# Later weight casts, two buffers for head outputs and an output projection one slot earlier, in a two-layer bidirectional mixer

### Which function is being tuned?

```python
def hgrn_gate(z, lb):
    f = lb + (1.0 - lb) * jax.nn.sigmoid(z)
    logf = jnp.log(jnp.maximum(f, GATE_FLOOR))
    k = (1.0 - lb) * jax.nn.sigmoid(-z)
    return heads(logf, H_A), heads(k, H_A)

def token_mixers(h, p, s0_h, s0_r, pos):
    proj = h @ p["w_in"]
    qa, zf, zb, ia, ga, qb, kb, vb, gb = jnp.split(proj, IN_OFFSETS, axis=-1)
    lg_f, k_f = hgrn_gate(zf, p["lb"][0])
    lg_b, k_b = hgrn_gate(zb, p["lb"][1])
    o_a, S_a = bidirectional_scan(heads(silu(qa)), k_f, k_b, heads(ia), lg_f, lg_b, s0_h)
    o_a = head_norm(o_a, p["hgrn_norm"], center=False) * silu(ga)
    ...            # four retention heads: the same scan with a scalar decay
    return jnp.concatenate([o_a, o_b], axis=-1) @ p["w_out"], S_a, S_b

def layer(x, cond, s0_h, s0_r, pos, p):      # run for both groups, DEPTH = 2
    mod = silu(cond) @ p["ada_w"] + p["ada_b"]
    sh_m, sc_m, g_m, sh_f, sc_f, g_f = split(mod, 6)
    h = rmsnorm(x, p["norm_mix"]) * (1.0 + sc_m) + sh_m
    y, S_a, S_b = token_mixers(h, p, s0_h, s0_r, pos)
    x = x + g_m * y
    h = rmsnorm(x, p["norm_ffn"]) * (1.0 + sc_f) + sh_f
    gate, up = split(h @ p["w_up"], 2)
    return x + g_f * ((silu(gate) * up) @ p["w_down"]), S_a, S_b
```

### Which lines change?

It has five parts. The casts of a layer begin in slot 6 in place of slot 2, and end in slot 37. Head outputs alternate between two buffers (the second lies in half of a tile that held keys), each with semaphores of its own. Item 35, the last head of the first block, is written straight into the input tile of the output projection. That projection comes before slot 44 in place of after it; its input tile is loaded in slot 41, without the part for the last head, and only its last matmul of a group waits for item 35. GpSimd's operation for the keys is gone: ScalarE takes the exponential over all 529 columns of the running sums, the boundary columns too, and the gated key is the difference of two neighbouring exponentials, where it was the product of key and exponential.

```diff
-                if 2 <= t < 34:
-                    cast_piece(l, t - 2)
+                if 6 <= t < 38:
+                    cast_piece(l, t - 6)
...
-    steps += [("slot", 44), ("out", 0), ("norm2", 0), ("slot", 45), ("up", 0, 0, 2), ("sum", 45), ("up", 0, 2, 4),
+    steps += [("out", 0), ("slot", 44), ("norm2", 0), ("slot", 45), ("up", 0, 0, 2), ("sum", 45), ("up", 0, 2, 4),
...
-            def project(w, src, key, nk=KC):
+            def project(w, src, key, nk=KC, last=None):
                 po = wait_bank(key)
                 for kc in range(nk):
+                    if kc == nk - 1 and last is not None:
+                        pw.wait_ge(s["oc"], C("oc", last))
...
-        och = sb("och_s", [128, TB], BF16)
+        och = [sb("och_s", [128, TB], BF16)]
...
-        KK = [rsn[d][:, :] for d in range(2)]
+        och += [rsn[1][:, 0:TB // 2].bitcast(BF16)]
...
-                if (l, j) in prev_o:
-                    n = stored(prev_o[(l, j)])
-                    vw.wait_ge(s[n], 16 * C(n, prev_o[(l, j)]))
+                p = prev_o.get(prev_o.get((l, j)))
+                if p is not None and p[1] == DIRECT:
+                    p = prev_o[prev_o[p]]
+                if p is not None:
+                    vw.wait_ge(s[stored(p)], 16 * C(stored(p), p))
...
-                ve.scalar_tensor_tensor(out=och[:, :], in0=pO[:, :], scalar=par[:, g0:g0 + 1], in1=sgg[:, :],
+                ve.scalar_tensor_tensor(out=oc[:, 7, :] if j == DIRECT else och[j % 2][:, :], in0=pO[:, :], scalar=par[:, g0:g0 + 1], in1=sgg[:, :],
...
-                ac.activation(out=BB[d], in_=BB[d], func=AF.Exp, scale=-1.0).then_inc(s["en"], 1)
+                ac.activation(out=BX[d][:, 0:529], in_=BX[d][:, 0:529], func=AF.Exp, scale=-1.0).then_inc(s["en"], 1)
...
-                    gw_.wait_ge(s["k"], C("k", (l, j, d)))
                     gw_.wait_ge(s["en"], C("en", (l, j, d)))
-                    po.tensor_tensor(out=c3(blk(Km[d], b)), in0=c3(KK[d]), in1=BB[d], op=ALU.mult).then_inc(s["Km"], 1)
-
-            def keys(l, t, dd):
...
-                    po.tensor_scalar(out=KK[d], in0=SG[d], scalar1=sm(O_NOML + o_), scalar2=sm(O_OML + o_),
-                                     op0=ALU.mult, op1=ALU.add).then_inc(s["k"], 1)
+                    po.tensor_tensor(out=c3(blk(Km[d], b)), in0=BB[d], in1=BP[d], op=ALU.subtract).then_inc(s["Km"], 1)
...
+                        if t == 41:
+                            load_oc(l, 0)
                         if t == 42:
                             load_x(l, 0)
                             loads_up_to(ahead + 4)
...
-                        if t == 43:
-                            load_oc(l, 0)
```

More of the change, by code:

```diff
@@ L40 @@
 C_M33 = 0
[L41 to L44, removed]
+C_HF = 266
+C_HB = 394
+C_Q = 522
+NCST = 524
 A_DP = 0
@@ L56 @@
 O_OML = 224
-O_NOML = 240
 O_THR = 256
@@ L70 @@
 NITEM = 40
+DIRECT = 35
 ADA_TILES = (48, 32)
@@ L557, in count_events @@
                         for d in range(2):
-                            for s in ("cl", "ln", "k"):
+                            for s in ("cl", "ln"):
                                 C.add(s, (l, w.proj, d))
@@ L603, in count_events @@
                     C.add("oc", (l, w.end))
-                    C.add("oc_out" if t < 45 else "oc_late", (l, w.end))
+                    if w.end != DIRECT:
+                        C.add("oc_%s%d" % ("out" if t < 45 else "late", w.end % 2), (l, w.end))
             elif st[0] == "n1":
@@ L718, in build_program @@
         EP = [rhf(22560 + d * 4164, TB) for d in range(2)]
-        LNF = [rhf(21504 + d * 4164, 528).rearrange("p (h x) -> p h x", h=2) for d in range(2)]
+        LNF = [rhf(21504 + d * 4164, 528) for d in range(2)]
         LNT = [rhf(21504 + d * 4164, 528).rearrange("p (h c t) -> p c h t", h=2, t=33) for d in range(2)]
@@ L725, in build_program @@
         BB = [BX[d][:, 1:529].rearrange("p (h c t) -> p c h t", h=2, t=33)[:, :, :, 0:32] for d in range(2)]
+        BP = [BX[d][:, 2 * d:2 * d + 528].rearrange("p (h c t) -> p c h t", h=2, t=33)[:, :, :, 0:32] for d in range(2)]
         BE = [rhf(23584 + d * 4166, 592).rearrange("p (k x) -> p x k", k=2)[:, 0:264:33, :] for d in range(2)]
@@ L776, in build_program @@
         sq16 = [sb("sq16_%d_s" % i, [128, TB], BF16)[:, :] for i in range(2)]
-        sqn1 = [sqh[:, :], sqn[1], och[:, :], KT[3][:, :, :].rearrange("p a b -> p (a b)")]
+        sqn1 = [sqh[:, :], sqn[1], och[0][:, :], KT[3][:, :, :].rearrange("p a b -> p (a b)")]
         par = sb("par_s", [128, NPAR], F32)
@@ L925, in head_outputs_before, with stored @@
             return None
-        def stored(item_key):
-            return "oc_out" if C.has("oc_out", item_key) else "oc_late"
+        def stored(k):
+            n = "oc_out%d" % (k[1] % 2)
+            return n if C.has(n, k) else "oc_late%d" % (k[1] % 2)
         def values_before(l, j):
@@ L1392, in slot @@
                     rotate(l, t, "q")
-            pw.wait_ge(setup_dve, 11)
+            pw.wait_ge(setup_dve, 10)
             for kc in range(KC):
@@ L1409, in tensor_program @@
                                 w = next_load()
-                            project(w_tile(w, f % 2), oc, ("out", l, i, f))
+                            project(w_tile(w, f % 2), oc, ("out", l, i, f), last=(l, DIRECT) if i == 0 else None)
                             if f >= 2:
@@ L1478, in root @@
                     aw.wait_ge(s["nt"], C("nt", (prev_norm[key], KC - 1)))
-                if key[0] == "n2":
-                    aw.wait_ge(s["Km"], C("Km", (key[1], 34, 1)))
+                if key[0] == "nn" and key[2] == 0:
+                    k = (key[1], NITEM - 1)
+                    aw.wait_ge(s[stored(k)], 16 * C(stored(k), k))
                 if key == ("nn", 0, NBLK - 1):
@@ L1578, in gate_logits @@
                 if p is not None:
-                    aw.wait_ge(s["k"], C("k", p + (d,)))
+                    aw.wait_ge(s["ln"], C("ln", p + (d,)))
                 if j % 5 == 0:
@@ L1590, in ret_copy @@
                 if i == 0:
-                    aw.wait_ge(s["k"], C("k", (l, j - 1, 1)))
+                    aw.wait_ge(s["ln"], C("ln", (l, j - 1, 1)))
                 elif ORDER1[l][i - 1] > 0:
@@ L2172, in gate_sums @@
                     vw.wait_ge(s["Km"], C("Km", prev_hgrn[(l, j)] + (d,)))
-                ones = cs(C_M33, 264)
-                first, second = LNF[d][:, 0, :], LNF[d][:, 1, :]
-                sum1, sum2 = BX[d][:, 0:264], BX[d][:, 265:529]
+                ones, ones1 = cs(C_M33, 264), cs(C_M33, 265)
                 if d == 0:
-                    late_ln, late, early_ln, early = second, sum2, rev(first), rev(sum1)
-                else:
-                    late_ln, late, early_ln, early = rev(first), rev(sum1), second, sum2
+                    late_ln, late = LNF[d][:, 263:528], BX[d][:, 264:529]
+                    early_ln, early = rev(LNF[d][:, 0:264]), rev(BX[d][:, 0:264])
+                else:
+                    late_ln, late = rev(LNF[d][:, 0:265]), rev(BX[d][:, 0:265])
+                    early_ln, early = LNF[d][:, 264:528], BX[d][:, 265:529]
                 if part == 0:
-                    mine(ve.tensor_tensor_scan(out=late, data0=ones, data1=late_ln, initial=0.0, op0=ALU.mult, op1=ALU.add))
+                    mine(ve.tensor_tensor_scan(out=late, data0=ones1, data1=late_ln, initial=0.0, op0=ALU.mult, op1=ALU.add))
                     return
@@ L2565, in vector_program @@
             vw.wait_ge(setup_dve, 8)
-            ve.tensor_scalar(out=sm(O_NOML, 16), in0=sm(O_OML, 16), scalar1=-1.0, scalar2=None,
-                             op0=ALU.mult).then_inc(setup_dve, 1)
             mine(ve.tensor_scalar(out=sm(O_THR, 16), in0=sm(O_OML, 16), scalar1=1e-30, scalar2=None, op0=ALU.max))
@@ L2574, in vector_program @@
             ve.tensor_tensor(out=sm(O_THR, 16), in0=sm(O_THR, 16), in1=sm(O_A, 16), op=ALU.mult).then_inc(setup_dve, 1)
-            vw.wait_ge(setup_dve, 11)
+            vw.wait_ge(setup_dve, 10)
             for kc in range(1, KC, 2):
@@ L2856, in slot @@
                     state_copies(l, t, 2)
-                    keys(l, t, 0)
                     decay_sums(l, t, 3)
@@ L2860, in slot @@
                     gated_keys(l, t, 1)
-                    keys(l, t, 1)
                     decay_sums(l, t, 2)
@@ L3012, in store_output @@
                 gw_.wait_ge(s["oc"], C("oc", (l, j)))
-                po.dma_start(out=oc_d[l, ORDER2[l][i], :, kind * 4 + h, :], in_=och[:, :]).then_inc(s["oc_late"], 16)
+                po.dma_start(out=oc_d[l, ORDER2[l][i], :, kind * 4 + h, :], in_=och[j % 2][:, :]).then_inc(s["oc_late%d" % (j % 2)], 16)
             first_casts()
-            gw_.wait_ge(setup_dve, 11)
+            gw_.wait_ge(setup_dve, 10)
             gw_.wait_ge(s["x_in%d" % x_buffer(-1, 1)], 16)
@@ L3141, in load_oc @@
                     sw.wait_ge(s["pj_dve"], C("pj_dve", ("rq",) + [k for k in roped if k[0] <= l][-1]))
-                n = stored((l, 35 + i))
```

(15 more changed lines are left out.)

### What does the profiler show before the change?

The page is one execution under the profiler, slowest core; times in us unless marked ns, Lnnn a source line. Parts: engine busy times, 40 slices in busy tenths (PEclk is TensorE's granted clock), DMA queues, the critical chain, the costliest instruction groups (busy, mean ns, idle before and its releaser), DMA issues.

```text
span 2605.8 us, 48553 instructions; the slowest of 8 cores (2579.0 to 2605.8 us)
## 1 busy us (share of the span) xinstructions
PE 2257.4 (87%) x15852; PEld 1174.5 (45%) x15852; DVE 1396.5 (54%) x2728; ACT 1285.2 (49%) x2112; POOL 833.8 (32%) x938
## 2 busy tenths in 40 slices
PE   2469788978599999999996979788869999999997
PEld 1235455545244444444444545545534444444443
DVE  3567888788414343434227888787852434243422
ACT  4657767687424333333327686767763323232321
POOL 0257868686210000000006687867631000000000
PEclk9689999999799999999999999999989999999999
DMA  8666564854565566665636747476136565655463
GB/s 246 128 98 113 102 117 84 142 94 83 150 194 177 178 204 189 196 190 155 184 100 122 121 83 125 83 134 105 45 126 212 176 188 192 198 190 179 153 186 121
DMA packets 139222, 381.81 MB, mean 147 GB/s; under 512 B 12576, under 2 KB 34592, under 8 KB 136544
## 3 DMA queue, kind: packets, MB, share of 16 engines
q1 hardware_dynamic: 111040, 299.25, 37.3%
q0 software_dynamic: 27936, 79.44, 20.4%
HBM read 421.64 MB, written 74.45 MB: 190 GB/s over the span
## 4 chain that ended last, share of the span: by engine, by line
PE 65%; DVE 9%; ACT 8%; issue 8%; DMA 7%; POOL 2%; SPq 0%; DVEq 0%; ACTq 0%; POOLq 0%
PE pj L1005 58%; DVE u_s L2116 3%; PE pj L1047 2%; DMA rr_s<-xT 2%; DMA o_cat<-och_s 2%; DMA rh_s<-ada_w 2%; ACT hT_s L1502 1%; DVE och_s L2197 1%; PE pO L1161 1%; ACT rh_s L1661 1%; POOL sgg_s L2823 1%; DMA tn_s<-ada_w 1%; PE pO L1150 1%; DVE rh_s L2183 1%; DVE am_s L2524 1%
## 5 line engine op out<-in xcount | busy, mean ns | idle before, releaser
L1005 PE MATMUL pj<-hT_s,rh_s 128*128 128x512 bf16 x3520 | 769.7, 381 | 16.3 <-ACT hT_s L1502 9.8
L1005 PEld LDWEIGHTS pj<-hT_s,rh_s 128*128 128x128 bf16 x3520 | 345.2, 98 | 435.9 <-issue 25.9
L2621 DVE TENSOR_TENSOR rh_s<-pj,u_s 128x512 bf16<-128x512 f32 x220 | 152.2, 692 | 566.9 <-PE pj L1005 502.1
L1005 PE MATMUL pj<-rh_s 128*128 128x512 bf16 x1760 | 382.8, 379 | 1.9 <-DVE rh_s L2621 1.9
L1960 ACT ACTIVATE u_s<-pj 128x512 f32<-128x512 f32 x220 | 130.8, 594 | 464.1 <-PE pj L1005 463.9
L1005 PEld LDWEIGHTS pj<-rh_s 128*128 128x128 bf16 x1760 | 172.1, 98 | 210.0 <-issue 2.8
L2116 DVE SCALAR_TENSOR_TENSOR u_s<-u_s,g_s,pP 128x128 f32<-128x128 f32 x624 | 214.0, 343 | 57.7 <-PE pP L1088 13.5
L1005 PE MATMUL pj<-hT_s,hw_s 128*128 128x512 bf16 x960 | 227.0, 386 | 12.8 <-ACT hT_s L1502 7.5
L1005 PE MATMUL pj<-hT_s,rr_s 128*128 128x512 bf16 x640 | 159.2, 396 | 5.4 <-ACT rh_s L1543 2.9
L1005 PE MATMUL pj<-hT_s,gw_s 128*128 128x512 bf16 x640 | 157.8, 391 | 5.4 <-DVE rh_s L2214 2.5
L2538 DVE SCALAR_TENSOR_TENSOR rr_s<-pj,small_s,rr_s 128x512 f32<-128x512 f32 x96 | 72.1, 751 | 157.8 <-PE pj L1005 157.8
(11 more groups left out here) (191 smaller groups left out, 3581.5 us busy)
## 6 DMA issues: line engine op xcount, KB each, us to landing
rh_s<-w_up_b SPq DMA_DIRECT2D x220, 512.0 KB, 3.9
rh_s<-w_down_b SPq DMA_DIRECT2D x80, 704.0 KB, 4.3
w_up_b<-w_up POOLq DMA_DIRECT2D x44, 512.0 KB, 6.9
tn_s<-ada_w POOLq DMA_DIRECT2D x80, 256.0 KB, 5.7
rh_s<-w_out_b SPq DMA_DIRECT2D x40, 512.0 KB, 4.3
rr_s<-xT SPq DMA_DIRECT2D x8, 2048.0 KB, 15.0
ro_s<-rope SPq DMA_DIRECT2D x32, 512.0 KB, 6.2
w_down_b<-w_down POOLq DMA_DIRECT2D x16, 704.0 KB, 8.9
```

Of the source, the lines that this page charges most:

```text
L1005: i = pe.matmul(po[:, :], lhsT=w[:, kc, :], rhs=src[:, kc, :], start=(kc == 0), stop=(kc == nk - 1))
L2621: ve.tensor_tensor(out=act[:, j, :], in0=pu[:, :], in1=gate[j % 2], op=ALU.mult).then_inc(s["pj_dve"], 1)
```

### How fast was the old version?

| what | value |
|---|---|
| median of 3 runs | 2598.68 us |
| lowest and highest | 2598.63 and 2606.5 us |
| the profiled execution's own time | 2606.87 us |
| its span, slowest core | 2605.8 us |
| spans of the 8 cores | 2579.0 to 2605.8 us |
| TensorE busy | 2257.4 us, 87% |
| VectorE, ScalarE, GpSimd busy | 54%, 49%, 32% |

### What was expected?

The prediction took TensorE, busy for 87% of the span, to set the time. Gains of 20 + 19 + 10 + 2 = 51 us from 2598.7 us gave about 2548 us, with a range of 2525 to 2578 us.

### Faster or slower?

Faster: a run takes 2.4% less time than it did.

The changed kernel takes 2541.61 us (median of 6 runs) where the kernel before takes 2604.37 us (6 runs); the ratio is 0.9763, with a 95% interval of 0.9745 to 0.9781. The profiled execution took 2547.08 us. Some executions had the cores of a die held at a lower clock; the ratios leave them out, and where few others remain the text compares the median core of an execution.

A forecast was written before the change was run, and what follows sets the result against it.

The forecast's parts named there:

- The removed key operation: GpSimd's 80 pieces, 70.6 us, in the loop of a slot between ScalarE's functions: one seventh counted as gain, 10 us.
- The casts near the start: Start of layer 0: first cast moved to slot 6, so TensorE waits less for conditioning tiles; 20 us gain.
- smaller casts: Slots 4 and 5, near the start: 4 us gain, counted within the 20 us.
- The fear that casts in later slots would cost it all again: Two large casts now in slots 6 and 7 may stop head weights and conditioning tiles of slots 6 to 10.
- The ends of the mixers: End of each layer's mixer: shorter TensorE waits, 14 us plus 5 us, together 19 us gain.
- the 14.7 and 3.5 us waits for the output buffer: Mixer ends of layers 0 and 1: the head output's write awaits its previous store; two buffers remove both waits.
- 4 us for output weights: Layer 0: the projection, moved up, asks for weights while the activations' load occupies the queue; 4 us taken off.
- the squares: Slot 44 now lies between projection and norm, so the 2.6 us wait for the squares goes in both layers.
- The clock: TensorE's clock, which falls after long stands, may give back 2 us more.
- The way to the other side: Later casts stop slots 6 to 10, slot 43's projection awaits weights, GpSimd's order adds waits: 2605 us; slower by over 0.3%: 0.03.

The follow-up runs named there:

- the stand-in: On the kernel before with the key operation removed, GpSimd does an equal-sized operation on constants at the old places, its result unused: ratio 0.9882.

### Why was the prediction right in its total, and how its parts were mis-sized?

The forecast was a gain of 51 us, 2548 us in all with a range of 2525 to 2578 us; 2541.61 us was measured, a gain of 62.8 us. The total held because of two errors of opposite sign. The removed key operation, for which 10 us were forecast, brought 33 to 46 us. The four other parts, for which 39 us were forecast (20 near the start and 19 at the ends of the mixers), brought 20 to 25 us on top of it (the changed kernel's median core took 2532.6 us, against 2552.9 and 2557.8 us with the key operation alone removed). That these nearly cancelled is luck.

**The main cause is the removed key operation on GpSimd.** With this operation removed and nothing else changed the median core went from 2598.6 us to 2552.9 us in the profiled executions, and by the smallest comparison (2557.8 us against the 2591.0 us of the kernel before beside it) it is still 33 us. The whole change moved the median core by 58 to 66 us. The forecast gave the operation 10 us, taken as one seventh of GpSimd's 70.6 us of work. That is the step that failed: the worth was sized by the busy time, while most of it came from what the operation held up. Before, ScalarE could not write its next sigmoid over the gate's tile until GpSimd had made the key from it, and on one core it stood 16.3 us for that in layer 1's long stretch alone (12 times), the stretch from the layer's first to its 35th head output. All waits of ScalarE for GpSimd in that stretch fell from 24.4 to 3.4 us (median of the eight cores). A kernel in which GpSimd did an operation of the same length (894 ns, for 886 ns) that nobody waited for kept about two thirds of the gain: its median core took 2567.3 us. The last third is GpSimd's time, 8 to 14 us, about what the forecast gave the whole part. The effect is seen where the mixer is balanced: layer 1's long stretch took 453.3 us before, 425.6 us after, and 428.8 us with this part alone.

The wait of ScalarE is not the only thing that the operation held up. In layer 1's long stretch VectorE's six copies of a start state took 18.5 us before, 3.5 us without the operation and 11.3 us with the stand-in, and TensorE's waits for VectorE went 37.1, 28.3 and 33.8 us with them. So the 8.4 us by which the stand-in lengthened this stretch stand beside 7.8 us of longer copies and 5.5 us more waits of TensorE for VectorE, while its waits for ScalarE didn't grow. In layer 0 the stand-in took back 8.0 us and the copies hardly changed (1.1 and 1.4 us); there too TensorE waited for VectorE, 27.6 and then 38.5 us. By these waits GpSimd's time acts through VectorE; what it held up there in layer 0 stays open. The copies' 7.2 us between the kernel before and the stand-in belong to the two thirds, so how much of these is the wait alone stays open as well.

The Trainium skill, on its page "Perfetto Trace Analysis", section "Optimization Strategy" under "Identifying Performance Opportunities", says to look for the gaps of the engine to be optimised and to follow the semaphore that each waits for back to what updates it. The trace agrees: TensorE waited for ScalarE's scaled keys and queries (13.4 us in layer 1's long stretch, 6.9 us without the operation), ScalarE waited for GpSimd's key (16.3 us), and these rows pointed to the operation's worth where GpSimd's busy row (70.6 us) didn't.

**The casts near the start.** The forecast was 20 us, half of the 31.5 us that TensorE stood for conditioning tiles and 4 us for smaller casts. It held in its sum; the 4 us were not measured by themselves. The longest such wait fell from 16.4 to 5.5 us on the slowest core, and with the casts put back in the changed kernel it was 16.7 us again, the first head output came 17.2 us later and the time was 13 to 20 us longer. The fear that casts in later slots would cost it all again was partly right: with the casts moved and nothing else, the first output came 16.5 us earlier and yet the time stayed the same (ratio 0.9986), as stores of head outputs landed late and VectorE stood 5.0 to 11.4 us on a core for the one output buffer in layer 1. The forecast had looked for this price at the weights and the conditioning tiles of slots 6 to 10; it came at the output stores. The second output buffer takes back at most 4 us of it in the changed kernel; which of the other parts hides the rest is not shown.

The Trainium skill, on the page "DMA: Bandwidth & Descriptors", section "Queues, rings and completion order", states that on each DMA engine the descriptors of a ring are consumed in ring order, and that an engine goes round between the rows with work packet by packet. The traces fit the first: with the casts moved alone a 128 KB store from SyncE's row, issued 4.1 us after a cast and behind a 512 KB load of its own row, landed 1.3 us after that load and freed its buffer only after 19.6 us. A conditioning tile issued by GpSimd just after a large cast landed late as well (waits of 15.1 and 16.4 us). The going round between rows is seen in no run here by itself. The lateness goes with the cast of output weights (1024 KB written): on the eight cores such a store landed after 14.6 to 21.1 us behind it, and after 3.7 to 5.9 us, in the kernel before, with no cast near.

**The ends of the mixers.** The forecast was 19 us: the 14.7 and 3.5 us waits for the output buffer, less 4 us for output weights, and 2.6 us in each layer for the squares. Measured were 9.0 us, 6.9 in layer 0 and 2.1 in layer 1. The mechanisms were right: the waits for the squares are gone, and those for the buffer nearly so. The price was too small. The projection came forward into the time in which 2 MB of activations were still on their way, and on the slowest core it stood 7.4 us for its first weights, and the granted clock was 0.50, the lower level of 1.2 GHz, from 651 to 653 us, right after that stand, and 0.94 from 655 to 662 us; the wait for the normalised activations went from 4.4 to 6.4 us, too. Nor was the second buffer the main part of it: with one buffer in the changed kernel the time was 2545.59 us, within 4 us of 2541.61 us, and layer 0's end took 83.6 us, no more than the 85.6 us with two. The direct head and the earlier projection carry this stretch; they were not separated from each other. The kernel without all three, measured by one execution, took 2560.47 us, 19 us more; 9 us of it are at the mixers' ends, and where the rest lies stays open.

**The clock.** 2 us were forecast as a rebound. The mean granted clock of the two dies went from 0.957 to 0.964 and 0.965. No run here separates that from the waits it follows.

**The way to the other side**, 2605 us by later casts and the projection's wait for weights, didn't come, but both of its mechanisms are in the traces: the projection's wait on seven of eight cores (0.3 to 7.4 us), and the casts' price when they are moved alone.

### What carries over to other kernels?

Before an operation is removed from an engine that isn't the bound, ask who is released by it, and what on other engines ran long beside it: here the gain was three to five times what the forecast had taken from the busy time. A transfer moved away from one tight place should be followed to the next; here moving the casts paid nothing alone and 13 to 20 us within the whole change. When a stage is moved forward, look at which of its inputs is still in flight: a stand for a buffer can turn into a stand for weights.

### What had not been expected of the hardware

After the removal of the key operation two ways to the gated key could be compared: the difference of two strided 128x512 views took 1117 ns on GpSimd, where the product of a plain tile and a strided view had taken 1250 ns.

A VectorE copy of 128x128 float32 took 0.2 us in some places of the kernel before and up to 4.6 us in others. The long ones ran beside GpSimd operations that followed each other without a gap, and on the core looked at (core 4) each of them ended about 0.1 us after one of these did.

A 128 KB store of a head output landed after 1.9 to 3.7 us in three of four cases between 640 and 690 us of the kernel before, and after 18.7 us in the fourth, behind the 2 MB load of activations; in the middle of a mixer it could hold its buffer for 19.6 us, behind a 512 KB load and the cast of output weights. The granted clock of TensorE was 0.50 right after a stand of 7.4 us.
